# One half of a projection unit a step, instead of a whole unit in every other step

**Profile.** The page is one execution under the profiler, slowest core; times in us unless marked ns, Lnnn a source line. Parts: engine busy times, 40 slices in busy tenths (PEclk is TensorE's granted clock), DMA queues, the critical chain, the costliest instruction groups (busy, mean ns, idle before and its releaser), DMA issues.

```text
span 1708.8 us, 17676 instructions
## 1 busy us (share of the span) xinstructions
PE 1516.0 (89%) x5988; PEld 928.7 (54%) x5988; DVE 1197.8 (70%) x3408; ACT 344.1 (20%) x988; POOL 635.7 (37%) x520
## 2 busy tenths in 40 slices
PE   8898898999998999999989998989997777777777
PEld 7887465655754566667767554545453333333233
DVE  0302776877665777888788776877778777777774
ACT  1312111221111334332211211111121111111111
POOL 0000333333333333443433344545555445445440
PEclk9999999999999999999999999999999999999998
DMA  8456999878999999999999999999999999999994
GB/s 300 170 197 259 386 415 368 343 289 332 412 421 420 421 372 356 399 377 363 421 421 420 414 410 421 421 421 420 421 422 422 421 417 420 422 419 412 417 411 178
DMA packets 91594, 647.16 MB, mean 379 GB/s; under 512 B 10224, under 2 KB 12272, under 8 KB 13552
## 3 DMA queue, kind: packets, MB, share of 16 engines
q0 software_dynamic: 73728, 536.90, 76.8%
q1 hardware_dynamic: 15584, 103.37, 15.7%
q10 hardware_dynamic: 2192, 5.77, 0.9%
HBM read 643.90 MB, written 2.10 MB: 378 GB/s over the span
## 4 chain that ended last, share of the span: by engine, by line
PE 57%; DMA 26%; DVE 9%; POOL 3%; issue 2%; ACT 2%; POOLq 0%; DVEq 0%; ACTq 0%
DMA rows<-table,idx 23%; PE py L1280 22%; PE pf L1067 8%; PE px L1244 4%; DVE rows L967 3%; DMA front<-table,idx 3%; PE pf L1135 3%; PE pf L1185 3%; POOL rows L547 3%; PE pf L1060 2%; PE pf L1097 2%; PE pf L1080 2%; PE px L1215 2%; PE px L1111 2%; PE pf L1146 1%
## 5 line engine op out<-in xcount | busy, mean ns | idle before, releaser
L547 POOL DMA_INDIRECT rows<-table,idx x440 | 543.4, 1235 | 952.0 <-PE py L1280 644.2
L1280 PE MATMUL py<-rows,diag 128*128 128x512 f32 x1460 | 696.5, 630 | 131.0 <-ACT diag L565 130.8
L1280 PEld LDWEIGHTS py<-rows,diag 128*128 128x128 f32 x1460 | 286.4, 201 | 500.2 <-issue 325.3
L967 DVE CUSTOM_DVE_ANT_0 rows<-rows,h 128x1024 f32<-128x1024 f32 x348 | 411.0, 1222 | 85.3 <-DMA rows<-table,idx 84.3
L565 ACT ACTIVATE g_exp<-g_arg 128x4 f32<-128x4 f32 x128 | 26.2, 205 | 885.3 <-DVE g_arg L976 885.3
L1280 PE MATMUL py<-front,diag 128*128 128x512 f32 x288 | 136.2, 623 | 27.7 <-ACT diag L565 27.7
L565 ACT ACTIVATE diag<-ident,coef 128x128 f32<-128x128 f32 x437 | 141.7, 391 | 82.8 <-DVE coef L980 82.2
L1067 PE MATMUL pf<-front,wring 128*128 128x144 f32 (+1 forms) x640 | 146.9, 388 | 2.5 <-DVE front L796 2.5
L967 DVE CUSTOM_DVE_ANT_0 rows<-rows,front 128x1024 f32<-128x1024 f32 x92 | 110.2, 1223 | 40.6 <-DMA rows<-table,idx 40.3
L1067 PEld LDWEIGHTS pf<-front,wring 128*128 128x128 f32 x640 | 99.9, 190 | 44.6 <-issue 3.5
L547 POOL DMA_INDIRECT front<-table,idx x72 | 91.2, 1267 | 85.8 <-PE py L1280 51.1
(11 more groups left out here) (162 smaller groups left out, 1501.7 us busy)
## 6 DMA issues: line engine op xcount, KB each, us to landing
wring<-weights SPq DMA_DIRECT2D x96, 1024.0 KB, 8.9
rows<-table,idx POOLq DMA_INDIRECT x440, 16.2
x<-x ACTq DMA_DIRECT2D x4, 512.0 KB, 7.6
front<-xT ACTq DMA_DIRECT2D x1, 1536.0 KB, 7.4
front<-table,idx POOLq DMA_INDIRECT x72, 20.9
sk_sb<-sk SPq DMA_DIRECT2D x1, 1024.0 KB, 19.2
out<-x ACTq DMA_DIRECT2D x2, 512.0 KB, 5.6
out<-h ACTq DMA_DIRECT2D x2, 512.0 KB, 7.8
```

What stands on the lines that cost most here:

```text
L547: nc.gpsimd.indirect_dma_start(out=row_of(SEL * j + at), out_offset=None, in_=table, in_offset=bass.IndirectOffsetOnAxis(ap=idx[:, j % 2, ...
L967: ins = dve.tensor_tensor_reduce(out=row[:, 0:D], in0=row[:, 0:D], in1=h2_of(j), scale=1.0, scalar=0.0, op0=ALU.mult, op1=ALU.add, accum_o ...
L1280: ins = mm(py[:, 512 * half:512 * half + 512], diag[:, BATCH * u + s, :], row[:, D + 512 * half:D + 512 * half + 512], start=False, stop=F ...
```

**Old kernel.**

| | us |
|---|---|
| time, median of 3 runs | 1709.63 (1707.36 to 1712.68) |
| the profiled execution's own time | 1710.55 |
| its span in the trace | 1708.8 |
| PE busy | 1516.0 (89%) |
| DVE busy | 1197.8 (70%) |
| ACT busy | 344.1 (20%) |
| POOL busy | 635.7 (37%) |
| HBM read, over the span | 643.90 MB, 378 GB/s |

**Computes.**

```python
h = rmsnorm(h_res, norm1_g)
proj = h @ w_in                       # b_a, c_a, u_a, q, k, v, gate_a, gate_b
y_a = (b_a * causal_dwconv(c_a * u_a, conv_w)) @ w_branch_a
o = stick_breaking_attention(heads(q), heads(k), heads(v))
y_b = o @ w_branch_b
mixed = jax.nn.sigmoid(gate_a) * y_a + jax.nn.sigmoid(gate_b) * y_b
h_res = h_res + mixed @ w_out
h2 = rmsnorm(h_res, norm2_g)
h_res = h_res + peer_layer(h2, ...)   # 8 heads x top 16 of 16384 experts, for each token
...
def expert_block(args):
    hb, ib, gb = args
    act = jax.nn.gelu(jnp.einsum('td,ted->te', hb, u_tab[ib]))
    return jnp.einsum('te,ted->td', gb * act, v_tab[ib])
```

**Patch.** The projection of the second front is issued in halves. Steps 0 to 5 take both halves of units 0 to 5, as before. Steps 6 to 13 take one half each (units 6 to 9), and steps 14 and 15 both halves of units 10 and 11. A unit's weights are loaded ahead of its first half and held until its second; eviction and convolution follow the second half. The products are the same ones in the same order within a unit.

```diff
-        CONV_UNITS = {6: 6, 8: 7, 10: 8, 11: 9, 13: 10, 15: 11}
+        HALVES = {b: ((b, 0), (b, 1)) for b in range(6)}
+        HALVES |= {b: ((6 + (b - 6) // 2, (b - 6) % 2),) for b in range(6, 14)}
+        HALVES |= {b: ((b - 4, 0), (b - 4, 1)) for b in (14, 15)}
...
-                units = (b,) if b < 6 else (CONV_UNITS[b],) if b in CONV_UNITS else ()
+                halves = HALVES.get(b, ())
...
                 if 6 <= b < PRIME_AT:
-                    attention(b - 6, units, 1, before, after, one_batch)
+                    attention(b - 6, halves, 1, before, after, one_batch)
...
             # SyncE: the loads of the weights
-            def proj(g, units):
-                for u in units:
-                    load(u, c_mm, UNIT_C * g + u + 1)
+            def proj(g, halves):
+                for u, half in halves:
+                    if half == 0:
+                        load(u, c_mm, UNIT_C * g + u + 1)
...
             # ScalarE: the evictions
-            def proj(g, units):
-                for u in units:
-                    proj_unit(g, u)
+            def proj(g, halves):
+                for u, half in halves:
+                    if half == 1:
+                        proj_unit(g, u)
...
             # VectorE: convolution
-            def proj(g, units):
-                for u in units:
-                    if 6 <= u < 10:
+            def proj(g, halves):
+                for u, half in halves:
+                    if half == 1 and 6 <= u < 10:
                         convolve(g, u, u - 6)
-                    elif u >= 10:
+                    elif half == 1 and u >= 10:
                         times_b(g, u, 2 * (u - 10))
...
             # TensorE
+            def proj_half(g, u, half):
 
                 n = width(g)
-                if u == 1 and g > 0:
-                    eng.wait_ge(sc_used, HEADS * (g - 1) + 2)
-                if u >= 2:
-
-                    eng.wait_ge(c_ev, UNIT_C * g + (u if u > 6 else u - 1))
-                w = w_unit[next_unit()]
+                if half == 0:
+                    if u == 1 and g > 0:
+                        eng.wait_ge(sc_used, HEADS * (g - 1) + 2)
+                    if u >= 2:
+
+                        eng.wait_ge(c_ev, UNIT_C * g + (u if u > 6 else u - 1))
+                    held_unit[0] = next_unit()
+                w = w_unit[held_unit[0]]
...
-                    for half in range(2):
-                        for c in range(DC):
-                            if u == 0 and half == 0:
-                                eng.wait_ge(h_ready, DC * g + c + 1)
-                            ins = mm(two_banks(u)[:, half, 0:n], w[:, c, half * P:(half + 1) * P],
-                                     hT[:, c, lo(g):lo(g) + n], start=(c == 0), stop=(c == DC - 1))
-                ins.then_inc(c_mm, 1)
+                    for c in range(DC):
+                        if u == 0 and half == 0:
+                            eng.wait_ge(h_ready, DC * g + c + 1)
+                        ins = mm(two_banks(u)[:, half, 0:n], w[:, c, half * P:(half + 1) * P],
+                                 hT[:, c, lo(g):lo(g) + n], start=(c == 0), stop=(c == DC - 1))
+                if half == 1 or (g == 0 and u in (2, 3)):
+                    ins.then_inc(c_mm, 1)
```

More of the change, by code:

```diff
@@ L329, in first_front @@
             for units in ((0,), (1,), (2, 3), (4, 5)):
-                step("proj", units)
+                step("proj", [(u, half) for u in units for half in range(2)])
             for n in range(SB_HEADS + 2):
-                attention(n, (6 + n,) if n < 6 else (), 0, before, after, nothing)
+                attention(n, ((6 + n, 0), (6 + n, 1)) if n < 6 else (), 0, before, after, nothing)
                 if n == SB_HEADS:
@@ L400, in step @@
                 if 6 <= b < PRIME_AT:
-                    attention(b - 6, units, 1, before, after, one_batch)
+                    attention(b - 6, halves, 1, before, after, one_batch)
                 else:
-                    before.get("proj", nothing)(1, units)
+                    before.get("proj", nothing)(1, halves)
                     one_batch()
-                    after.get("proj", nothing)(1, units)
+                    after.get("proj", nothing)(1, halves)
                 if b in GATES:
@@ L1025, in _ @@
             units_used = []
+            held_unit = [0]
             def next_unit():
@@ L1042, in head, with proj @@
                     ins.then_inc(ssum_mm, 1)
[L1044 to L1048, removed]
+            def proj(g, halves):
+                for u, half in halves:
+                    proj_half(g, u, half)
+            def proj_half(g, u, half):
                 n = width(g)
-                if u == 1 and g > 0:
-                    eng.wait_ge(sc_used, HEADS * (g - 1) + 2)
-                if u >= 2:
-                    eng.wait_ge(c_ev, UNIT_C * g + (u if u > 6 else u - 1))
-                w = w_unit[next_unit()]
+                if half == 0:
[5 more added lines that the diff above has]
+                w = w_unit[held_unit[0]]
                 if u in (2, 3):
-                    for t in range(2 if g == 0 else 3):
+                    for t in range(2 * half, 2 if g == 0 or half == 0 else 3):
                         for c in range(DC):
@@ L1061, in proj_unit @@
                                      hT[:, c, P * t:P * t + P], w[:, c, :], start=(c == 0), stop=(c == DC - 1))
-                else:
-                    for half in range(2):
-                        for c in range(DC):
-                            if u == 0 and half == 0:
-                                eng.wait_ge(h_ready, DC * g + c + 1)
-                            ins = mm(two_banks(u)[:, half, 0:n], w[:, c, half * P:(half + 1) * P],
-                                     hT[:, c, lo(g):lo(g) + n], start=(c == 0), stop=(c == DC - 1))
-                ins.then_inc(c_mm, 1)
+                    if g == 0 and half == 1:
+                        return
+                else:
+                    for c in range(DC):
[5 more added lines that the diff above has]
+                    ins.then_inc(c_mm, 1)
             def logits(f, heads):
```

**Predicted.** TensorE and VectorE alternating bound steps 6 to 15: of 149.3 us about 21 won, 7 and perhaps 1 given back, leaving 135, a gain of 14. For the kernel, 1709.6 - 13 gives 1696.5 us, range 1691.5 to 1703.5.

**After the run.** The kernel now needs 0.8% less time.

The changed kernel takes 1695.87 us (median of 5 runs, 1692.03 to 1698.0) against 1709.63 us before (median of 5 runs too by then). The ratio is 0.992, with a 95% interval of 0.9905 to 0.9936: 13.8 us faster. The profiled executions, 1710.55 us before and 1694.93 us after, lie 15.6 us apart.

The account below looks back on a forecast made before the run.

Parts of the forecast that it names:

- floor of TensorE: Steps 6 to 15 of the first tile: after the change TensorE's floor is about 128 us.
- floor of 127 us for the transfers: Steps 6 to 15: transfers need 0.85 of 149.3 us, so some waits for rows return, perhaps 1 us.
- The limit: Steps 6 to 15, 149.3 us: TensorE and VectorE alternate; steps without a unit leave TensorE 4.5 us idle.
- What was to be won: Steps 6 to 15: 13.1 us of idle time plus about 3 us at each of some three gaps, together about 21 us.
- the second term: Row products behind some three gaps, stretched about 3 us each because they wait for diagonals one by one.
- What was to be given back: Steps 6 to 15: VectorE later at several steps, an estimated 7 us over eight steps; waits for rows perhaps 1 us.
- the gain passes to the end: Behind step 15 transfers run full (share 1.01), so all that follows starts earlier and nothing absorbs the gain.
- The way to a slower kernel: Evened steps meet late rows at every batch and VectorE falls behind: about 1716 us; slower given 0.03.

**Why the prediction was right, and where it erred.**

The main cause of the measured 13.8 us: in its program order VectorE does a unit's convolution, and stands for ScalarE's eviction of the 10.6 us unit ahead of it (25.0 us in all over steps 6 to 15), before it takes up the next batch. So the next step's first diagonal matrix was begun 9.8 us after the unit's end (step 6's unit), TensorE ran out of other work before that (13.1 us idle in all), and its granted clock then fell. With halves the diagonals are begun as late after a unit's end (10.3 us in step 8), but TensorE has half a unit to do meanwhile, and is idle for 4.5 us in all; VectorE, which now waits for a half of 5.4 us at a time, stands 5.1 us for evictions. Two runs carry this. With whole units in the very steps in which the changed kernel finishes its own, the kernel took 1706.5 us and still had three gaps of 3.2 to 3.7 us. With the old places and only the convolution moved behind the next batch on VectorE, it took 1692.4 us and the gaps were gone. A third run kept the kernel before and only filled TensorE's waits with 53 products that nobody reads, so that the clock did not fall; it took 1707.6 us.

The numbers of these kernels side by side, each stretch from the start of step 6's logits on TensorE to the start of its row products of step 15:

| | before | halves | whole units, late places | waits filled | convolution later |
|---|---|---|---|---|---|
| stretch, us | 149.14 | 133.52 | 144.11 | 145.59 | 128.73 |
| TensorE busy, us | 136.05 | 129.06 | 132.24 | 140.16 | 127.42 |
| TensorE idle, us | 13.1 | 4.5 | 11.9 | 5.4 | 1.3 |
| VectorE's waits for a unit's eviction, us | 25.0 | 5.1 | 16.2 | 21.7 | 0 |
| granted clock | 0.93 | 0.99 | 0.96 | 1.00 | 1.00 |
| whole kernel, us | 1709.6 | 1695.9 | 1706.5 | 1707.6 | 1692.4 |

The last three ran at another time, beside the kernel before at 1710.7 us.

In the kernel with the waits filled 12.8 us of the busy time are the fillers (4.51 + 2.17 + 3.62 + 2.50), which leaves 127.4 us for the work, the same as with the convolution later. So the work takes 127.4 us at full clock, and 8.6 us of the busy time before (136.05 - 127.42) were lost to the slow clock; with the halves 1.6 us (129.06 - 127.42). The prediction put this floor of TensorE at 128 us. Its floor of 127 us for the transfers, 0.85 of 149.3, was too high: with the halves they took 124 us (0.93 of 133.52).

Point by point:

- **The limit was named rightly.** The prediction read the steps as an alternation of TensorE and VectorE, with the wait for the eviction as the reason of the gap. With VectorE's convolution moved behind the next batch and nothing else changed, TensorE's idle time fell from 13.1 to 1.3 us. That half a unit put into the gap would fill it held too: in step 8 TensorE was through with its other work at 298.91 us and the first diagonal was begun at 302.68, and the half hides these 3.8 us.
- **What was to be won, about 21 us, was near: 13.1 us of idle time and 8.6 us of slow products, 21.7 us.** (The prediction's terms, 13.1 us and three times about 3, add up to 22.) But the cause given for the second term failed. The prediction said that the row products behind the wait take 6.66 us instead of 3.60 because they wait for their diagonal matrices one by one. Both diagonals were there 0.2 us after the first product began (297.40 against 297.17 us); the granted clock during the products was 0.54. With the waits filled by products that nobody reads, they started as late and took 3.70 us. That the term came out was luck as far as its reason goes: 3 us a gap was read from the measured row, and the granted clock of 0.78 for the same step, which stood in the prediction's own rows, was not used. Part of the 8.6 us lay elsewhere, in the attention's sums behind the wait of step 9 (4.46 us at a granted clock of 0.62).
- **What was to be given back, 7 us and 1 us for rows, was 6.1 us in all:** 4.5 us of idle time and 1.6 us of slow clock. The price was forecast as VectorE becoming the later engine at several steps, now that the convolutions stand in steps 7, 9, 11 and 13. The three remaining waits (1.49, 0.90 and 2.06 us) do end with VectorE's work, but they lie in two steps only, 8 and 12, behind the convolutions of steps 7 and 11; ahead of the first VectorE is busy 13.78 of 15.00 us between 290 and 305 us. In step 12 two waits, 0.90 and 2.06 us, again lower the clock: the query products behind them take 4.72 us where 3.73 is usual. VectorE's waits for gathered rows were 2.9 us, not 1; they came at two of the rows of step 7's batch, whose products on TensorE were not late for it.
- **That the gain passes to the end** held: in the two profiled executions the part behind the start of step 15's row products is 1284.07 and 1284.39 us long. (In those with the waits filled and with the convolution later it was 1287.4 and 1287.0 us, though neither edit touches it, so this part is known to about 3 us.) The transfers' share in the stretch rose from 0.85 to 0.93, with 371 GB/s moved instead of 329. The two profiled executions differ by 15.6 us, as the stretch does; the medians differ by 13.8 us, and since single executions of one kernel scatter over 5 to 8 us, nothing is read from the 1.8 us between.
- **The way to a slower kernel**, gathered rows that come late at every batch while VectorE falls behind with convolution and top-k in one step, did not come about: rows were late twice, by 1.7 us at most. Two of the four convolutions, in steps 9 and 13, do meet the last piece of top-k in the same step, but TensorE waited in neither of these steps nor in the ones behind them.

The stretch was forecast at 135 us for a window of 149.3, so a gain of 14; it was 15.6 us there and 13.8 us in the median. That the forecast of 1696.5 us lies 0.6 us from the measured 1695.87 is partly luck, since the stretch gained more than was forecast and the medians less than the stretch.

**What to carry to other kernels.**

An engine's wait stands where its program order puts it: when one engine of an alternating pair stands for a long unit of the other before it starts the next round's critical work, the gap appears one round later, and either splitting the unit, so that half of it fills the gap (10.6 us here against whole units in the same places), or moving the waiting work behind the critical work closes it; the second gave 18.3 us here and the first 13.8 us, each against its own runs of the kernel before. The intervals of the two ratios overlap (0.9878 to 0.992, 0.9905 to 0.9936), so that the second is better rests on the stretches, 128.73 us against 133.52, of one profiled execution each. When TensorE's products behind a wait take longer than the same products elsewhere, read the granted clock of that stretch and the end of their inputs before naming a cause. And do not count the clock's loss as a gain of its own: with the waits filled by products that nobody reads only 3.6 of 8.6 us came off the stretch, because the other engine was the next limit.

**What was not expected of the hardware.**

```profile
333.54:338.00 4.46, 4.46 (x21) 3.88 (x21) 4.46 (x8) 0.04 (x1) 1.79 (x2) 0.62 1.00 421
376.35:382.50 6.15, 6.15 (x8) 2.58 (x9) 5.80 (x16) 2.69 (x9) 0.94 (x1) 0.57 0.82 313
408.18:413.50 5.32, 5.32 (x8) 2.01 (x8) 4.54 (x15) 0.98 (x4) 1.06 (x2) 0.68 1.00 408
```

After, behind the 0.90 and 2.06 us of step 12, and behind the single wait of 1.49 us in step 8, where it did not fall:

```profile
363.88:370.60 6.72, 6.72 (x42) 6.43 (x42) 6.24 (x17) 0.70 (x4) 1.79 (x2) 0.75 0.97 357
...
309.26:311.00 1.74, 1.74 (x13) 1.69 (x14) 1.74 (x4) 0.06 (x1) 1.42 (x2) 1.00 1.01 410
```

In the kernel with the waits filled, single waits of 1.29 and 2.07 us between full bursts left the clock at 1.00 over the whole stretch.
